# Ten row buffers and four weight slots in place of eight and five

### What does this kernel compute?

```python
def merge_branches(ys, gates, w_branch, w_out):
    B, T, _ = gates.shape
    g = jax.nn.sigmoid(gates.reshape(B, T, N_BRANCH, D_MODEL))
    proj = jnp.einsum('btne,ned->btnd', jnp.stack(ys, axis=2), w_branch)
    return jnp.sum(g * proj, axis=2) @ w_out

def peer_ffn(h, wq, keys, u, v):
    ...
    def one(args):
        xb, eb, gb = args
        a = jax.nn.gelu(jnp.einsum('nkd,nd->nk', u[eb], xb), approximate=False)
        return jnp.einsum('nk,nkd->nd', gb * a, v[eb])
```

### What was edited?

Two more row buffers of 4 KB a partition are made, and one weight slot of 8 KB a partition fewer, so the memory in use is the same. SPARE gets a third pair, so the first stage and layer 0's modulation have 4 + 3 slots instead of 5 + 2. All the rest follows from the constants: the slot of a load (and so which earlier block it waits for), and the row of a gather (and so which earlier row it waits for).

```diff
-ROWS = 8
-SPARE = ((4, 5), (6, 7))
+ROWS = 10
+SPARE = ((4, 5), (6, 7), (8, 9))
...
-RING = 5
+RING = 4
```

### What does the profiler show before the change?

How to read it: one execution, slowest core, us unless ns; L and a number is a source line. 1 busy time by engine, 2 the same in 40 slices (tenths; PEclk the granted TensorE clock), 3 DMA queues, 4 the chain that set the end, 5 groups by cost and what they waited for, 6 DMA issues and landing times.

```text
span 3593.8 us, 40266 instructions
## 1 busy us (share of the span) xinstructions
PE 2582.4 (72%) x14508; PEld 1650.0 (46%) x14508; DVE 1872.9 (52%) x4858; ACT 476.7 (13%) x1269; POOL 1669.8 (46%) x1540
## 2 busy tenths in 40 slices
PE   8888577888975565757666885787889661666287
PEld 6686455545874433324454144563568651100011
DVE  1334987413357637544478148843243878844801
ACT  2312012311110121110001001132111000000000
POOL 0000377352014525555544756754400367777775
PEclk9999778898997758877788997898989876866599
DMA  9666699788578999988899988997856799999997
GB/s 349 260 249 235 247 353 380 285 335 329 232 267 320 378 416 393 389 322 319 334 355 342 409 332 290 391 353 293 337 199 228 304 346 381 394 408 408 334 407 317
DMA packets 280417, 1187.82 MB, mean 331 GB/s; under 512 B 33000, under 2 KB 36104, under 8 KB 235164
## 3 DMA queue, kind: packets, MB, share of 16 engines
q0 software_dynamic: 221184, 805.40, 58.7%
q1 hardware_dynamic: 51576, 369.79, 26.3%
q10 hardware_dynamic: 7460, 10.06, 0.8%
HBM read 1181.15 MB, written 3.94 MB: 330 GB/s over the span
## 4 chain that ended last, share of the span: by engine, by line
PE 31%; POOL 23%; DMA 20%; DVE 16%; issue 9%; ACT 2%; ACTq 0%; DVEq 0%; SPq 0%; POOLq 0%
POOL rows L2269 23%; DMA rows<-in_peer_u,picked 10%; DMA rows<-in_peer_v,picked 9%; PE bank L951 7%; PE bank L928 5%; PE bank L1249 4%; PE bank L954 3%; DVE rows L2201 3%; PE bank L1207 3%; PE bank L1181 2%; PE bank L875 1%; PE bank L917 1%; PE bank L885 1%; DVE x L1747 1%; DVE arena L1825 0%
## 5 line engine op out<-in xcount | busy, mean ns | idle before, releaser
L2269 POOL DMA_INDIRECT rows<-in_peer_u,picked x768 | 926.7, 1207 | 1360.8 <-DVE picked L2201 417.0
L2201 DVE CUSTOM_DVE_ANT_0 rows<-rows,h 128x1024 f32<-128x1024 f32 x768 | 922.0, 1224 | 455.5 <-DMA rows<-in_peer_u,picked 443.1
L2269 POOL DMA_INDIRECT rows<-in_peer_v,picked x768 | 742.9, 967 | 535.7 <-PE bank L1249 357.4
L1249 PE MATMUL bank<-rows,spread 128*32 128x512 f32 x3072 | 753.1, 685 | 297.4 <-DMA rows<-in_peer_v,picked 280.3
L1249 PEld LDWEIGHTS bank<-rows,spread 128*32 128x32 f32 x3072 | 110.1, 115 | 882.3 <-DMA rows<-in_peer_v,picked 708.3
L928 PE MATMUL bank<-ring,hT 128*128 128x256 f32 x1920 | 470.3, 404 | 9.7 <-ACT hT L1345 9.7
L951 PE MATMUL bank<-hT,ring 128*128 128x128 f32 x2944 | 395.6, 292 | 93.3 <-DVE arena L1861 66.3
L951 PEld LDWEIGHTS bank<-hT,ring 128*128 128x128 f32 x2944 | 378.0, 208 | 114.9 <-issue 94.4
L928 PEld LDWEIGHTS bank<-ring,hT 128*128 128x128 f32 x1920 | 385.9, 205 | 76.6 <-ACT hT L1345 11.0
L954 PE MATMUL bank<-arena,ring 128*128 128x128 f32 x1440 | 198.4, 283 | 0.0
L1861 DVE TENSOR_TENSOR arena<-bank,arena 128x128 f32<-128x128 f32 x192 | 55.7, 290 | 264.8 <-ACT arena L1403 259.4
(11 more groups left out here) (248 smaller groups left out, 2300.4 us busy)
## 6 DMA issues: line engine op xcount, KB each, us to landing
ring<-in_blocks SPq DMA_DIRECT2D x326, 1024.0 KB, 8.3
rows<-in_blocks SPq DMA_DIRECT2D x22, 1024.0 KB, 7.1
rows<-in_peer_u,picked POOLq DMA_INDIRECT x768, 7.8
rows<-in_peer_v,picked POOLq DMA_INDIRECT x768, 7.5
arena<-in_keys ACTq DMA_DIRECT2D x4, 1024.0 KB, 8.1
out<-x SPq DMA_DIRECT2D x3, 512.0 KB, 6.5
states<-in_states ACTq DMA_DIRECT2D x2, 520.0 KB, 12.2
x<-in_x_sample SPq DMA_DIRECT2D x1, 1024.0 KB, 20.6
```

The lines of the kernel that those rows point to most:

```text
L1249: last = pe.matmul(bank[EXPERT_BANKS[hf]][at:at + 32, :], spread_w[:, w0:w0 + 32], r[:, hf * 512:(hf + 1) * 512], start=c == 0, stop=c == 31)
L2201: row_used(v.tensor_tensor_reduce(out=r, in0=r, in1=h2[:, local(t), :], scale=1.0, scalar=0.0, op0=ALU.mult, op1=ALU.add, accum_out=act2[: ...
L2269: g.indirect_dma_start(row[m % ROWS], None, flat[kind], bass.IndirectOffsetOnAxis(ap=at, axis=0))\
```

### How fast was the old version?

| | before |
|---|---|
| time, median of 3 (lowest to highest) | 3592.97 us (3588.21 to 3596.08) |
| time of the profiled execution, and its span | 3595.58 us, 3593.8 us |
| TensorE matmul busy | 2582.4 us, 72% |
| VectorE busy | 1872.9 us, 52% |
| GpSimd busy | 1669.8 us, 46% |
| DMA, mean over the span | 331 GB/s |
| granted TensorE clock, mean | 0.829 |

### Faster or slower?

Slower: a run takes 1.4% more time than it did.

| | before | after |
|---|---|---|
| time, median | 3589.25 us (6 runs, 3586.19 to 3596.08) | 3643.18 us (6 runs, 3635.46 to 3646.96) |
| ratio to before, 95% interval | | 1.0145 [1.013, 1.016] |
| profiled execution, and its span | 3595.58 us, 3593.8 us | 3636.82 us, 3635.0 us |
| TensorE matmul busy | 2582.4 us | 2589.9 us |
| DMA, mean | 331 GB/s | 327 GB/s |

The kernel became 54 us slower. The work and the bytes are the same. The first view is the waits of TensorE after the change (us in total, times, longest us). The first line answers to the earlier trace rows. The two lines of 951, the first matmul of a merge, are what changed most: before, this line waited 8.1 us in 4 times for "issue" (nothing that the profile can name), never by name for a block, and 66.3 us in 14 times for VectorE.

The account below looks back on a forecast made before the run. The prediction saw two limits: the weight loader held by matmuls still using the oldest slot, and the gathers' consumers waiting for rows. It summed 3593 + 120 (stalls) - 60 (rows) to about 3653 us, range 3585 to 3735.

Parts of the forecast that it names:

- The number of stalls: Weight ring in merges: five visits of a tile run on the ring alone, eight gate-block loads each, 40 stalls.
- The size of a stall: Merges on TensorE: with five slots 5.4 us of a block's trip were covered; about 5 us more per stall, 200 us.
- The share on the path: Merge stalls on TensorE: part falls beside gathers or under normal waits; 60% kept, +120 us.
- The loader: Loader of weight blocks: held most by matmuls on the oldest slot, by the merges' second half 1116.6 us in 48 waits.
- dense projections change little: Dense projections: they keep three blocks ahead in the shorter ring and change little; no size given.
- The rows: Gathers after runs of merges: two more rows lie ready, about 1.3 us each; 8% of 723 us of waits, 60 us saved.
- No gain where the transfers are full: Stretches of gathers alone: transfers already run at 409 GB/s with a share of 1.03, so two more rows gain nothing.
- The strongest way to the other side: Whole kernel: most merge stalls hide under gathers, deeper row buffer takes 15% of row waits, 3550 us; chance of faster 0.12.
- the terms of +120 and -60 us: Whole kernel: +120 us for merge stalls from one weight slot fewer, -60 us for two more rows in flight.

### Why was the prediction right, and where its terms were off?

The forecast was 3653 us with a range of 3585 to 3735; the time was 3643.18 us. The main cause of the slowdown is the ring of four slots taken in turn. A gate block serves two merges, a branch block four. Count between the end of the block that a load replaces and its own first use only the jobs that use weight blocks: with five slots in turn, 33 gate blocks have a lead of two such jobs (of two merges, mostly); with four slots the same 33, and 5 blocks of the output projection, have none. For 26 of the 33 no job of any kind stands between. With four slots in place of five and eight rows as before (and the third spare pair in the first stage), the kernel took 3726.12 us against 3591.90 us, 134 us more. With the change as it is, but each load put into the slot that is done earliest, which gives those blocks their two jobs of lead again, it took 3534.71 us in place of 3643.18, and the waits of merges for blocks fell from 193.6 to 23.4 us.

- **The number of stalls.** The prediction took 40 gate loads, eight for each of five visits of a tile. The plan has 38 loads without lead in this count, 33 of them gate blocks; where another job stands between two merges the lead is not zero. The trace shows 31 waits of a merge for its block, and in 26 the loader issued only when the merge before had ended.
- **The size of a stall.** It took 5 us more for each, 200 us on TensorE, as a trip of 8.3 us of which two merges had covered 5.4. The 31 waits took 193.6 us, 6.2 us each, where the kernel before had 8.1 us of unnamed waits at the merge's first matmul and none named for a block: 185.5 us more. The total was close, by two errors that offset each other: fewer stalls than 40, and each of them more than 5 us. The picture of the kernel before was off, for about 3 us left at each of 40 loads would be 116 us, and the trace has those 8.1. And the merge's first matmul had also waited 66.3 us for VectorE before, and this wait is gone. It is absent in both kernels with stalls and 64 to 66 us in the four without, so the likely reading is that VectorE catches up while TensorE waits for weights. The idle time of the matmul stream before that line rose by only 212.7 - 93.2 = 119.5 us.
- **The share on the path.** It kept 60% of the stalls, +120 us. The ring alone measured +134 us by the medians, +127 us by the ratio. With the ring alone TensorE was idle 89.7 us more (1101.1 against 1011.4) and its matmuls were busy 41.1 us longer (2623.5 against 2582.4). The prediction had no term for the second, so its share of 60% was a guess that came out, and not a thing that the runs confirm. The slower clock behind a stall, below, is a part of the 41.1 us: the merge's first matmul has 24.4 us of them (435.6 us busy against 411.2 us).
- **The loader.** The prediction said that the loader is held most of all by the merges' second half, 1116.6 us. The projections of line 928 held it longer, 1139.4 us. These waits of the loader price nothing by themselves: after the change they are 1222.6 and 1099.7 us. That dense projections change little came out: no matmul of line 928 waited for a block before or after.
- **The rows.** It took 60 us for two more rows in flight. Without the stalls they are worth 58 us (3592.69 against 3534.71 us, each load in the slot that is done earliest of four). With the stalls, the ratios to the kernel before, 1.0353 with eight rows and 1.0145 with ten, differ by 0.0208, about 75 us of 3592; their intervals leave 56 to 93 us, so whether a stall makes rows worth more stays open. The reason was that a run of merges lets the rows pile up, and the timeline shows it. The first two lines are the kernel before, the second two the changed kernel, each after the same run of merges:

```profile
1763.68 1.92 PE L1249 MATMUL bank<-rows,spread 128*32 128x512 f32 x16
1775.01 1.92 PE L1249 MATMUL bank<-rows,spread 128*32 128x512 f32 x4 [9.41 <-DMA rows<-in_peer_v,picked]
```

```profile
1808.85 2.77 PE L1249 MATMUL bank<-rows,spread 128*32 128x512 f32 x20
1819.22 1.92 PE L1249 MATMUL bank<-rows,spread 128*32 128x512 f32 x4 [7.60 <-DMA rows<-in_peer_v,picked]
```

  Four matmuls use up one v row. Before, four rows lay ready and then TensorE waited 9.41 us; after, five lay ready and it waited 7.60 us. Gathers of u and v alternate here, so two buffers more give one row of each kind. Over the kernel the waits of both engines for rows fell by 124.5 us (723.4 to 598.9). Not all of this is the rows' doing: with four slots and still eight rows they were already down to 262.2 + 414.4 = 676.6 us, presumably because rows land during the stalls, and the two rows took the other 77.7 us. Without the stalls the two rows took 47.9 us (680.8 to 632.9).

- **No gain where the transfers are full.** The prediction said that a stretch of gathers alone gains nothing at 409 GB/s. The end of the changed kernel moves the same (the last numbers of the row: GpSimd busy with its count, granted clock, DMA share, GB/s):

```profile
3490.00:3560.00 70.00, 56.57 (x218) 7.99 (x216) 0.00 (x0) 1.42 (x7) 52.92 (x57) 1.00 1.03 409
```

- **The strongest way to the other side** was 3550 us, if the stalls hid under gathers. They did not: four slots alone cost 134 us.

Taken together, the terms of +120 and -60 us stand against about +127 and -75 us by the ratios to the kernel before, whose sum is by construction the measured 0.0145, or 52 us of 3592. Both were a little too small, and in the sum this cancels in part: the forecast of +60 us was closer than its reasons.

### What carries over to other kernels?

When a ring of buffers is made shorter, count for each load how many jobs lie between the end of the block that it replaces and its own first use; buffers in turn with contents of different lifetimes can fall from a lead of two jobs to none for one slot less. Here this cost about 130 us, and choosing the slot whose content ends first took it away with the same memory: the fifth slot was then worth 12 us (3592.69 against 3580.80; the intervals of the two runs leave -2 to 22 us), and its memory was worth 58 us as row buffers. Test a trade of memory as two changes: this one looked like a loss of 54 us, and was a loss of 127 us beside a gain of 75.

### What did the runs show of the hardware that was not expected?

A stall costs more than its wait. After 8.32 us without a matmul, the granted clock of the next merge was 0.54, near the lower level of 1.2 GHz, and its 16 matmuls took 3.66 us. The chain of the same trace, from the merge before the stall on (start, us), has them beside 1.79 us at the full 2.4 GHz:

```profile
1728.41 1.79 PE bank L951 x16
1730.20 0.89 PE bank L954 x8
1731.09 8.32 issue
1739.41 3.66 PE bank L951 x16
1743.07 0.89 PE bank L954 x8
1743.96 1.79 PE bank L951 x16
```

The windows of the changed kernel over the stall, the merge behind it, and the next ones (stretch, its length, busy times of TensorE, its weight loads, VectorE, ScalarE and GpSimd; clock, DMA share, GB/s):

```profile
1731.10:1739.40 8.30, 0.00 (x0) 0.02 (x1) 4.22 (x15) 2.46 (x5) 2.73 (x3) 0.80 1.00 392
1739.40:1743.10 3.70, 3.69 (x18) 3.70 (x19) 0.00 (x0) 0.00 (x0) 0.00 (x0) 0.54 1.02 423
1743.10:1749.30 6.20, 6.20 (x60) 6.08 (x62) 1.17 (x4) 0.56 (x2) 0.00 (x0) 1.00 0.39 159
```

A shorter wait did the same. In the kernel with ten rows and each load in the slot that is done earliest, one merge waited 3.67 us; its clock was then 0.55, and its 16 matmuls took 3.56 us (the windows of the wait and of that merge):

```profile
1703.94:1707.60 3.66, 0.00 (x0) 0.02 (x1) 0.58 (x2) 0.28 (x1) 0.00 (x0) 0.98 1.02 412
1707.60:1711.20 3.60, 3.59 (x18) 3.60 (x19) 0.00 (x0) 0.00 (x0) 0.00 (x0) 0.55 0.93 390
```

The Trainium skill, page "TensorE: Matmul & The Clock Gate", section "Loop structure matters more than you think", warns that in a loop with a long wait for a DMA between its matmuls, each of them runs on the slow clock. This trace agrees, with 0.54 behind the stall and 1.00 in the stretch that follows.

Over the kernel it shows in the groups of lines after the change (busy us, mean ns of one):

```profile
L1249 PE MATMUL bank<-rows,spread 128*32 128x512 f32 x3072 | 716.4, 666 | 267.1 <-DMA rows<-in_peer_v,picked 243.4
L951 PE MATMUL bank<-hT,ring 128*128 128x128 f32 x2880 | 415.3, 306 | 203.9 <-issue 114.3
```

Before, line 951 had 395.6 us busy for 2944 matmuls (0.134 us each) and has 415.3 us for 2880 now (0.144 us each), about 28 us more for the same work. The sums over rows went the other way, from 753.1 to 716.4 us with the same 3072 matmuls; why, no run shows. So the mean clock of the changed kernel, 0.830 against 0.829, hides both. With four slots and eight rows, where the sums over rows took 746.0 us, the stalls do show in the mean: 0.813 to 0.822 in its four runs, against a median of 0.830 in the 18 of the kernel before.
